# A decode step: the first half of each sample's cache pages, read by page loads on SyncE instead of gathers on GpSimd

## What was changed

X[0] is filled by SyncE. For each sample it waits for the last transposes of the sample before out of X[0], and then for each of 16 pages reads the page's number from the table in SBUF into a register and issues one load of 8 partitions x 16 x 2 KB (256 KB). The loads of sample b + 2 stand on SyncE's queue between the window loads of sample b and its window store, those of the first two samples in front of all windows. GpSimd keeps the gathers of X[1] and of the chosen blocks. TensorE waits for all 16 loads of X[0] ahead of its first transpose out of it, where it had waited for each half of the gathers.

```diff
--- before.py
+++ after.py
@@ -1241,7 +1241,7 @@
         mv = flat[:, 128:148].rearrange("p (t s) -> p t s", t=5)
 
         pages_in, rb_r = sem("pages_in"), sem("rb_r")
-        x_in = [[sem("x_in0a"), sem("x_in0b")], keep["x_in1"]]
+        x_in0, x_in1 = sem("x_in0"), keep["x_in1"]
         edge = [sem("edge0"), sem("edge1")]
         w_in, w_out, new_in = sem("w_in"), sem("w_out"), sem("new_in")
         g_in, v_r, kn_r = sem("g_in"), sem("v_r"), sem("kn_r")
@@ -1338,6 +1338,9 @@
                 sp.dma_start(Wt[127:128, 0:3], io["win"][b:b + 1, 509:512]).then_inc(w_in, 16)
                 sp.dma_start(Wt[127:128, 3], new(1024, 512)).then_inc(w_in, 16)
                 sp.dma_start(Vg[SL:SL + 1, NT - 1].rearrange("p h d -> p (h d)"), new(768, 256)).then_inc(new_in, 16)
+
+            def store_window(b):
+
                 sp.wait_ge(w_in, 64 * b + 64)
                 sp.dma_start(io["win_sample"][b].rearrange("(p t) e -> p t e", p=P), Wt[:]).then_inc(w_out, 16)
 
@@ -1353,11 +1356,27 @@
                     bank, k = place[(g, b, u)]
                     sp.wait_ge(tr[bank], k + 1)
 
+            def whole_pages(b):
+
+
+                if b:
+                    read(b - 1, 3)
+                for n in range(HP):
+                    page = sp.value_load(keep["pgp"][2 * b:2 * b + 1, n:n + 1], min_val=0, max_val=cache.shape[0] - 1)
+                    sp.dma_start(X[0][n * (P // HP):(n + 1) * (P // HP)],
+                                 cache[bass.ds(page, 1), :, 0:2 * KVH * DH]
+                                 .rearrange("a (q r) e -> (a q) r e", r=CD)).then_inc(x_in0, 16)
+
+            whole_pages(0)
+            whole_pages(1)
             for b in range(NB - 2):
                 window(b)
+                whole_pages(b + 2)
+                store_window(b)
             read(NB - 1, 1)
             weights(0)
             window(NB - 2)
+            store_window(NB - 2)
             read(NB - 1, 3)
             weights(1)
             for n in range(2):
@@ -1366,6 +1385,7 @@
                 sp.dma_start(z[t], io["x"][t * P:(t + 1) * P]).then_inc(z_in, 16)
             sp.dma_start(gb, io["ln"].unsqueeze(0).to_broadcast([P, 2, D])).then_inc(gb_in, 16)
             window(NB - 1)
+            store_window(NB - 1)
             sp.wait_ge(mm_r, NQT)
             weights(2)
             sp.wait_ge(ss, NB)
@@ -1394,16 +1414,16 @@
             nc.gpsimd.memset(pn[:], 0.0).then_inc(init, 1)
             nc.gpsimd.memset(sc[:], FORCED).then_inc(init, 1)
 
-            def rows(b, half, part):
-                if b and part == 0:
+            def rows(b, part):
+                if part == 0:
                     for u in (6, 7):
-                        bank, k = place[(3 - 2 * half, b - 1, u)]
+                        bank, k = place[(1, b - 1, u)]
                         pool.wait_ge(tr[bank], k + 1)
                 for r in range(8 * part, 8 * part + 8):
                     pool.indirect_dma_start(
-                        out=X[half][:, r, :], out_offset=None, in_=pairs,
-                        in_offset=bass.IndirectOffsetOnAxis(ap=row[:, 2 * b + half, r:r + 1], axis=0),
-                    ).then_inc(x_in[half][part], 16)
+                        out=X[1][:, r, :], out_offset=None, in_=pairs,
+                        in_offset=bass.IndirectOffsetOnAxis(ap=row[:, 2 * b + 1, r:r + 1], axis=0),
+                    ).then_inc(x_in1[part], 16)
 
             def chosen(b, q):
 
@@ -1423,14 +1443,12 @@
                             in_offset=bass.IndirectOffsetOnAxis(ap=gi[b % 2][0:n, a:a + 1], axis=0),
                         ).then_inc(g_in, 16)
 
-            rows(0, 0, 0)
-            rows(0, 0, 1)
             for p in range(NB + 1):
                 for q in range(4):
                     if p:
                         chosen(p - 1, q)
-                    if p + 1 < NB:
-                        rows(p + 1, 1 - q // 2, q % 2)
+                    if q < 2 and p + 1 < NB:
+                        rows(p + 1, q)
 
         @block.tensor
         def _(pe):
@@ -1444,8 +1462,10 @@
 
                 k, half = g % 2, half_of(g)
                 a, hp, jg = u % 2, u // 2 % 2, u // 4
-                if u % 4 == 0:
-                    pe.wait_ge(x_in[half][jg], 128 * b + 128)
+                if half == 1 and u % 4 == 0:
+                    pe.wait_ge(x_in1[jg], 128 * b + 128)
+                elif u == 0:
+                    pe.wait_ge(x_in0, 256 * b + 256)
                 bank = free((g, b, u))
                 for j in range(4):
                     mm = nc.tensor.transpose(tb[bank][:, j * P:(j + 1) * P],
```

## The program it belongs to

```python
past = cache_kv[page_table].reshape(B, past_len, 4, NSA_KV_HEADS, NSA_DH)
rows_full = jnp.concatenate([past, rows_new], axis=1)
...
kc = compress(rows[:, :, 0], cmp_w1[0], cmp_w2[0], cmp_pe[0])
vc = compress(rows[:, :, 1], cmp_w1[1], cmp_w2[1], cmp_pe[1])
o_cmp, p = cmp_attention(q, kc, vc, qpos)
...
sel = select_blocks(p, qpos, kb.shape[2])
o_slc = selected_attention(q, kb, vb, sel, qpos)

def compress(rows, w1, w2, pe):
    ...
    sub = rows[:, :n_sub * CMP_D].reshape(B, n_sub, CMP_D, NSA_KV_HEADS, NSA_DH)
    proj = jnp.einsum('bnjhd,rjde->rbnhe', sub, w1.reshape(CMP_R, CMP_D, NSA_DH, CMP_HID))
    ...
    return jnp.einsum('bnhe,ed->bnhd', jax.nn.silu(h), w2)
```

## Where the time went without the edit

| what | value |
|---|---|
| time, median of 3 runs | 2336.54 us (2334.29 to 2337.88) |
| the profiled execution | 2331.56 us, its span 2329.7 us |
| TensorE matmul busy | 2212.1 us (95%) |
| GpSimd busy | 643.1 us (28%) |
| HBM read | 222.36 MB |
| software DMA queue (GpSimd's) | 32256 packets, 106.46 MB, 15.4% of 16 engines |
| hardware DMA queue (SyncE's) | 34040 packets, 136.54 MB, 16.7% of 16 engines |

### One profiled run, no edit

How to read it: one execution, slowest core, us unless ns; L and a number is a source line. 1 busy time by engine, 2 the same in 40 slices (tenths; PEclk the granted TensorE clock), 3 DMA queues, 4 the chain that set the end, 5 groups by cost and what they waited for, 6 DMA issues and landing times. The chain is left out here.

```text
span 2329.7 us, 25499 instructions
## 1 busy us (share of the span) xinstructions
PE 2212.1 (95%) x9921; PEld 1473.2 (63%) x9921; DVE 898.7 (39%) x1853; ACT 576.5 (25%) x1067; POOL 643.1 (28%) x685
## 2 busy tenths in 40 slices
PE   8999999999989999999979999998989999798997
PEld 7888888888878877777745454444545454333442
DVE  0445355453510044444543434434343444231126
ACT  0233112332100032323323233333333333100013
POOL 0000000000010033333473365655565653322000
PEclk9999999999989999999979999999999999899999
DMA  5222222212221321111053253635545454723113
GB/s 197 74 76 69 73 73 73 81 64 73 65 85 61 109 74 37 48 44 39 35 157 109 89 157 113 183 116 163 156 124 167 131 171 144 276 65 131 72 73 146
DMA packets 66388, 244.26 MB, mean 105 GB/s; under 512 B 10948, under 2 KB 28496, under 8 KB 53872
## 3 DMA queue, kind: packets, MB, share of 16 engines
q1 hardware_dynamic: 34040, 136.54, 16.7%
q0 software_dynamic: 32256, 106.46, 15.4%
HBM read 222.36 MB, written 20.59 MB: 104 GB/s over the span
## 5 line engine op out<-in xcount | busy, mean ns | idle before, releaser
L1469 PE MATMUL dpH<-XT,w 128*128 128x512 f32 x1024 | 521.0, 617 | 13.2 <-issue 11.3
L279 PE MATMUL pj<-xT,strips 128*128 128x260 f32 x2304 | 520.9, 385 | 8.3 <-DMA xT<-d_xT 8.3
L279 PEld LDWEIGHTS pj<-xT,strips 128*128 128x128 f32 x2304 | 435.0, 191 | 79.0 <-issue 14.4
L1421 POOL DMA_INDIRECT KV<-d_cache,gi x256 | 240.8, 940 | 349.6 <-PE dtb L1568 240.9
L754 PE MATMUL mpj<-xT,strips 128*128 128x260 f32 x1280 | 313.2, 390 | 6.8 <-ACTq L959 5.7
L754 PEld LDWEIGHTS mpj<-xT,strips 128*128 128x128 f32 x1280 | 232.5, 191 | 65.3 <-issue 27.5
L1469 PEld LDWEIGHTS dpH<-XT,w 128*128 128x128 f32 x1024 | 170.0, 193 | 136.0 <-issue 131.3
L1670 ACT ACTIVATE XT<-dtb 64x512 f32<-64x512 f32 x256 | 151.8, 593 | 382.1 <-PE dtb L1451 380.6
L1669 DVE COPY XT<-dtb 64x512 f32<-64x512 f32 x256 | 176.2, 688 | 171.2 <-PE dtb L1451 168.7
L1003 POOL TENSOR_SCALAR old<-old,rd 128x128 f32<-128x128 f32 (+3 forms) x128 | 137.4, 1086 | 188.7 <-DVE rd L1104 188.5
L985 POOL COPY PT<-old 64x256 f32<-64x256 f32 x16 | 9.8, 611 | 650.8 <-ACTq L959 649.9
(11 more groups left out here) (295 smaller groups left out, 2366.1 us busy)
## 6 DMA issues: line engine op xcount, KB each, us to landing
strips<-d_w_in SPq DMA_DIRECT2D x61, 1024.0 KB, 4.9
xT<-d_w_out SPq DMA_DIRECT2D x4, 4096.0 KB, 13.7
d_win_sample<-Wt SPq DMA_DIRECT2D x8, 1024.0 KB, 5.3
Xr<-d_w_out SPq DMA_DIRECT2D x2, 4096.0 KB, 14.2
Wt<-d_win SPq DMA_DIRECT2D x8, 896.0 KB
xT<-d_xT SPq DMA_DIRECT2D x4, 1040.0 KB, 11.1
Sold<-d_state SPq DMA_DIRECT2D x8, 512.0 KB, 5.5
d_hgrn_sample<-Snew SPq DMA_DIRECT2D x8, 512.0 KB, 3.9
```

The lines of the kernel that those rows point to most:

```text
L279: mm = nc.tensor.matmul(pj[b][:, a, 0:TH], w[b][:, k, :], xT[:, k, a * TH:(a + 1) * TH], start=(k == 0), stop=(k == KT - 1))
L1421: pool.indirect_dma_start(out=KV[0:n, t - 2 * q, h, :], out_offset=None, in_=heads, in_offset=bass.IndirectOffsetOnAxis(ap=gi[b % 2][0:n, ...
L1469: mm = nc.tensor.matmul(pH[g % 2][:], w1[:, g % 2, n, :], XT[g % 2][:, jp, :, r:r + HSUB], start=(n == 0), stop=(n == NS - 1))
```

## Timing with the edit

The kernel now needs 8.6% more time.

The changed kernel took 2537.96 us (2517.23 to 2553.89, 10 runs) against 2336.69 us (2330.59 to 2337.88, 10 runs) of the kernel before: a ratio of 1.0864, 95% interval 1.0825 to 1.0902. It is 201 us slower, inside the range and on the side that was forecast; the point forecast of 2590 us was 52 us too high.

The account below looks back on a forecast made before the run. TensorE was taken to bound the decode phase. Waits for X[0] of 30 us in seven samples and 48 us in the first, 258 us in all, gave 2337 + 258 = 2595 us; predicted 2590 us, range 2330 to 2650.

Parts of the forecast that it names:

- Little to win: Decode phase: TensorE sets the pace, waiting only 27.6 us on VectorE's index chain and 18.5 us on chosen rows.
- The deadline of the buffer: Loads into X[0] must land within 32 us for the first sample and about 50 us for each other.
- The time of sixteen loads: Page loads filling X[0] for one sample: estimated 80 us, so waits of 48 us first, then 30 us each.
- bounds of 14 and 224 us: Sixteen page loads per sample: 14 us if fully overlapped, 16 x 14 = 224 us if one after the other.
- its upper bound: Sixteen page loads one after the other, each at the wide load's rate per partition: 224 us.
- forecast 258 us: TensorE's total added wait for X[0]: seven samples at 30 us each and the first at 48 us.
- How the loads miss each other: Page loads into X[0]: each writes only 8 partitions, successive ones overlap partly, not wholly, hence 80 us per sample.

## Looking back

### Why the prediction was right, and which terms were off

The main cause of the loss: each of the sixteen page loads that fill the buffer X[0] for a sample writes eight partitions that lie side by side, and loads of that shape fill it at 51 to 66 GB/s (4.19 MB in 64 to 82 us). TensorE leaves that buffer free for about 53 us per sample, so it waits, 154.6 us in all of the 193.6 us by which the profiled execution became longer. With the eight partitions of each load put four apart, and nothing else of the loads changed, the kernel took 2349.6 us in place of 2537.96 us, and that wait was 6.2 us. With each load spread over 128 partitions it took 2340.03 us and the wait was gone. With the narrow loads kept and SyncE's register reads removed it still took 2524.14 us.

- **Little to win: right.** The prediction held that TensorE sets the pace of the decode phase and hardly waits for gathered pages, so that relieving GpSimd would bring nothing. With loads that land in time, spread over all partitions, GpSimd's busy time was 517.3 us for 643.1 us before, and the kernel still took 1.0029 times the time before (1.0014 to 1.0044). TensorE's wait for VectorE's chain that works out which rows to gather, which a lighter GpSimd might have shortened, was 26.2 us there, for 27.6 us before.
- **The deadline of the buffer: right.** The prediction gave the loads 32 us for the first sample and about 50 us for each other, from the first and last transposes. The first loads were issued at 1214.1 us, and TensorE was ready at 1295.6 - 49.5 = 1246.1 us: 32 us. For the other samples it was about 53 us, the mean load of 67.9 us less the mean wait of 15.0 us.
- **The time of sixteen loads: the step that was mis-sized.** The prediction estimated 80 us between bounds of 14 and 224 us. The first sample's loads took 81.5 us, and its wait was 49.5 us for a forecast 48. The seven others took 72.0, 64.9, 63.8, 74.1, 65.0, 68.6 and 67.2 us, 67.9 in the mean, from the first issue to the first transpose. So they cost 154.6 - 49.5 = 105.1 us, 15.0 each, where 30 each and 210 in all were forecast. This term alone is 105 us too high. The 80 us were a choice between the bounds with no row for a narrow load behind it; that the first sample hit it so closely was in part luck, since the rate per partition behind its upper bound is not what held these loads back (last point below).
- **What the prediction left out.** The loads that crawl into eight partitions slow the other transfers beside them: GpSimd's gathers into the other page buffer took a median of 16.2 us to land during the first sample's loads, for 3.7 us in the same stretch before, and TensorE waited 25.5 us for such gathers over the run, where it had not waited for them. In the two kernels whose loads did not crawl they landed in 3.7 and 3.8 us again and the waits were 3.1 and 2.4 us, so this is in the main a consequence of the same cause. Then TensorE's own work became longer by 20.4 us: 15.4 us in the decode phase, beside a lower granted clock after the waits (below), and 5.0 us before it, which the change does not explain. The waits on chosen rows rose by 8.9 us, and the index chain's fell by 16.0 us. Together these are 39 us of loss that no term had. So of the forecast 258 us, 105 did not come, 1.5 more came at the first sample, and 39 came from elsewhere: 258 - 105 + 1.5 + 39 = 193.5 us, where the profiled spans differ by 193.6 us. That the point forecast was only 52 us too high is so partly luck: one term too large stood against terms left out. And the range reached from a gain of 7 us to a loss of 313 us, so to lie inside it says little; the waits say more.
- **How the loads miss each other: the picture was only half right.** The prediction said that narrow loads take long because successive ones only partly overlap, each at the low rate of its few partitions. Being narrow was not enough: eight partitions four apart are as narrow and landed 7.6 us after the last issue, for 35.8 us with adjacent ones. What counts is which partitions a load writes.

The Trainium skill ("SBUF — State Buffer", "Door 1: The DMA port swizzle") says that four neighbouring partitions share one of 16 ports of about 27 GB/s, and that a transfer's rate follows the number of ports it reaches. By it, eight adjacent partitions have two ports and eight that lie four apart have eight; an estimate from its figure is 77 us for 4.19 MB through two ports. The runs agree: 76.6 us when no register reads slowed the issue, 81.5 us with them, and 38.1 us with the partitions four apart, where the issue alone took 31 us. The later samples, 64 to 74 us, were somewhat faster than two ports at a time would allow by that figure, so by it successive loads do overlap a little.

What stays open: which partitions share a way in, beyond the two cases measured (side by side, and four apart), was not tried; nor were distances of two, eight or sixteen. How fast loads with partitions four apart can be is not shown either, since their issue set the pace (4.19 MB in 38.1 us, 110 GB/s, is the least). The kernels with loads over 128 partitions and with partitions four apart are still 0.3% and 0.7% slower than the kernel before. The differences of TensorE's waits and matmul time nearly add up to their longer spans: 8.3 of 7.9 us over 128 partitions (9.9 on the rows of the chosen blocks, 3.1 on X[1], -1.4 on the index chain, -3.3 of matmul time) and 18.3 of 17.9 us four apart (7.5, 2.4, -1.4 and 3.6, and the 6.2 us of late loads at the first sample). Why the waits on chosen rows grew, from 18.5 us in two pieces to 28.4 and 26.0 us in seven, was not tried.

### What to carry to other kernels

When a transfer is cut into many small loads, look at which partitions each one writes, not only at the bytes and the number of loads: sixteen loads of 256 KB into eight adjacent partitions each took 64 to 82 us, with the partitions four apart those of the first sample had landed 8 us after the last issue, and one 4 MB load takes 14 us. Before moving work off an engine that is not the bound, compute the deadline of the buffer it fills (last read to first read of the next use, here 32 and 53 us) and hold the new transfer's time against it. A transfer that crawls can also delay what runs beside it on other queues (gathers of another engine landed in 16.2 us for 3.7 us here), so look at the landing times of the neighbours as well.

### What the runs showed of the hardware that was not expected

SyncE's issue of a load depends on its shape and not only on its bytes: 0.75 us for 8 partitions of sixteen 2 KB pieces, 0.33 us for 128 partitions of one piece, both 256 KB. The register read that feeds it went the same way: 0.79 us in the median among the adjacent narrow loads, 0.75 us among those four apart, 0.27 us among the wide ones. The two rows below show it for the changed kernel and for the one with loads over 128 partitions (ns min/median/max):

```profile
L1365 SPq TENSOR_LOAD <-pgp x128: 450/789/897, 1213.0 to 2111.1; - x128
```

```profile
L1365 SPq TENSOR_LOAD <-pgp x128: 263/271/540, 1208.0 to 1914.1; - x128
```

So in these kernels the register reads were slow where the issue of the loads between them was slow, whether or not the loads crawled into the buffer; why was not tried. Without register reads SyncE issued the first eight adjacent loads 0.7 us apart, and from the tenth on 3.3 to 5.8 us apart, about as fast as the earlier ones landed.

TensorE lost more than the wait itself. In the stretch of the first wait (columns: matmul, weight load, VectorE, ScalarE and GpSimd busy us, then the granted clock, the DMA share and GB/s):

```profile
1214.00:1296.00 82.00, 28.59 (x99) 16.66 (x98) 12.49 (x20) 11.70 (x19) 15.12 (x16) 0.62 0.67 103
```

The mean granted clock was 0.62 while TensorE was busy for 28.6 of 82 us, which lies between its two levels of 1.2 and 2.4 GHz. In the 4.9 us right after that wait it was 0.50, the lower level, and the transposes there took a median of 418 ns, where those of the whole run take 273 ns; in the next 29.5 us, with TensorE busy throughout, it was 0.99. Over the run the granted clock was 0.94 for 0.973 before, beside 15.4 us of longer matmul time in the decode phase; with loads over 128 partitions it was 0.976 and the matmul time of the whole run 2208.9 us, for 2212.1 us before.
